# Grouping of turns and weighing in the first attention of a fused two-block kernel

**Profile.** The page is one execution under the profiler, slowest core; times in us unless marked ns, Lnnn a source line. Parts: engine busy times, 40 slices in busy tenths (PEclk is TensorE's granted clock), DMA queues, the critical chain, the costliest instruction groups (busy, mean ns, idle before and its releaser), DMA issues.

```text
span 1562.8 us, 22036 instructions
## 1 busy us (share of the span) xinstructions
PE 1490.4 (95%) x8808; PEld 1243.7 (80%) x8808; DVE 789.1 (50%) x1499; ACT 671.4 (43%) x1105; POOL 556.9 (36%) x488
## 2 busy tenths in 40 slices
PE   6999999999989999999999999999998988999997
PEld 5898988888868878888788987666787866777776
DVE  2868267274486324451476313777424445545433
ACT  6333334332433342214540224777523524777752
POOL 2534233323335374446333233333522341131241
PEclk9999999999999999999999999999998998999998
DMA  6533324234211145443212120200111120001011
GB/s 217 176 108 110 118 71 135 81 106 136 56 54 55 55 161 187 137 134 109 95 55 79 41 79 0 75 21 21 32 53 55 54 64 4 18 13 32 28 55 54
DMA packets 134918, 122.48 MB, mean 78 GB/s; under 512 B 17844, under 2 KB 130624, under 8 KB 134816
## 3 DMA queue, kind: packets, MB, share of 16 engines
q1 hardware_dynamic: 134702, 121.04, 24.7%
q10 hardware_dynamic: 114, 0.03, 0.0%
HBM read 116.60 MB, written 2.10 MB: 76 GB/s over the span
## 4 chain that ended last, share of the span: by engine, by line
PE 83%; DVE 11%; ACT 2%; issue 2%; DMA 0%; POOL 0%; SPq 0%; DVEq 0%; ACTq 0%
PE ps L2172 10%; PE ps L2174 10%; PE ps L2173 10%; PE ps L2674 3%; PE ps L2233 3%; PE ps L2495 3%; PE ps L2663 3%; PE ps L2486 3%; PE ps L2393 3%; PE ps L2392 3%; PE ps L2394 2%; PE ps L2261 2%; DVE q_two L1478 2%; PE ps L2164 2%; PE ps L2651 2%
## 5 line engine op out<-in xcount | busy, mean ns | idle before, releaser
L1233 POOL TENSOR_TENSOR w_lo<-raw,w_hi 128x512 fp32r<-128x512 f32 x320 | 423.3, 1353 | 654.3 <-ACT w_hi L727 643.4
L2172 PE MATMUL ps<-h_hi,w_hi 128*128 128x512 f32 x632 | 252.8, 400 | 7.7 <-DVE u_g L1677 4.3
L2174 PE MATMUL ps<-h_hi,w_lo 128*128 128x512 f32 x632 | 247.0, 391 | 0.0
L2173 PE MATMUL ps<-h_lo,w_hi 128*128 128x512 f32 x632 | 246.9, 391 | 0.0
L727 ACT ACTIVATE w_hi<-raw 128x2048 fp32r<-128x2048 f32 (+1 forms) x77 | 145.5, 1890 | 126.7 <-PE ps L2174 52.0
L2172 PEld LDWEIGHTS ps<-h_hi,w_hi 128*128 128x128 f32 x632 | 119.3, 189 | 36.3 <-issue 11.5
L2174 PEld LDWEIGHTS ps<-h_hi,w_lo 128*128 128x128 f32 x632 | 119.1, 188 | 25.6
L2173 PEld LDWEIGHTS ps<-h_lo,w_hi 128*128 128x128 f32 x632 | 119.4, 189 | 23.4 <-issue 0.2
L2060 DVE CUSTOM_DVE_ANT_0 prob_b<-ps,no_mask 128x768 f32<-128x768 f32 x64 | 61.2, 957 | 72.6 <-PE ps L2653 71.3
L2164 PE MATMUL ps<-w_hi,h_hi 128*128 128x256 f32 x256 | 73.6, 287 | 0.0
L2165 PE MATMUL ps<-w_lo,h_hi 128*128 128x256 f32 x256 | 72.4, 283 | 0.0
(11 more groups left out here) (459 smaller groups left out, 3549.1 us busy)
## 6 DMA issues: line engine op xcount, KB each, us to landing
raw<-in_w_in_dram SPq DMA_DIRECT2D x32, 1024.0 KB
raw<-in_ada_w_dram SPq DMA_DIRECT2D x12, 1024.0 KB
raw<-in_a_w_in_dram SPq DMA_DIRECT2D x10, 1024.0 KB
raw<-in_w_in_dram SPq DMA_DIRECT2D x16, 512.0 KB
ada_strip<-in_ada_w_dram SPq DMA_DIRECT2D x7, 1024.0 KB, 6.3
ada_half<-in_ada_w_dram SPq DMA_DIRECT2D x10, 512.0 KB, 3.6
raw<-in_b_w_in_dram SPq DMA_DIRECT2D x5, 1024.0 KB
raw<-in_w_proj_a_dram SPq DMA_DIRECT2D x4, 1024.0 KB
```

The costliest lines, as they stand in the source:

```text
L1233: last = nc.gpsimd.tensor_tensor(w_lo[:, ph.w(s), p], raw[:, s % 2, p], w_hi[:, ph.w(s), p].bitcast(F32), ALU.subtract)
L2172: mm(ps[:, j, :], wh[:, k, c], xh[:, k, :], start=(k == 0), stop=False)
L2173: mm(ps[:, j, :], wh[:, k, c], xl[:, k, :], start=False, stop=False)
L2174: last = mm(ps[:, j, :], wl[:, k, c], xh[:, k, :], start=False, stop=(k == KT - 1))
```

**Timings so far.**

- time, median of 3 runs: 1564.2 us
- the profiled execution's own time: 1564.62 us
- its span in the trace: 1562.8 us, 22036 instructions
- PE (TensorE matmul) busy: 1490.4 us, 95%
- PEld (TensorE weight load) busy: 1243.7 us, 80%
- DVE (VectorE) busy: 789.1 us, 50%
- ACT (ScalarE) busy: 671.4 us, 43%
- POOL (GpSimd) busy: 556.9 us, 36%
- chain that ended last: PE 83%, DVE 11%, ACT 2%, issue 2%

**Computes.**

```python
def block(i):                       # BLK = 128 queries, 3 * BLK local keys, C = 256 context keys
    ...
    s_loc = jnp.einsum('bqhgd,bkhd->bhgqk', qs, ks).astype(jnp.float32) * scale
    s_loc = jnp.where(valid, s_loc, NEG_INF)
    s_ctx = jnp.einsum('bqhgd,bkhd->bhgqk', qs, kc).astype(jnp.float32) * scale
    sink = jnp.broadcast_to(sink_logit[None, :, :, None, None], s_loc.shape[:-1] + (1,))
    p = jax.nn.softmax(jnp.concatenate([s_loc, s_ctx, sink], axis=-1), axis=-1).astype(dt)
    n_loc = 3 * BLK
    return (jnp.einsum('bhgqk,bkhd->bqhgd', p[..., :n_loc], vs)
            + jnp.einsum('bhgqk,bkhd->bqhgd', p[..., n_loc:-1], vc))
...
y = (o * jax.nn.silu(g)) @ w_o
```

**Patch.** All key blocks of a quad are turned before any is weighed. The first two turns come ahead of the scores of head 2, the others between the scores of heads 2 and 3, and all the weighing of the quad follows in one group, ahead of the next quad's first scores. The turns go round three banks (4, 5 and 7), the outputs have bank 6 alone, and there are five buffers of turned probabilities (the fifth has another place in the last key head). ScalarE and VectorE copy the quad's blocks early in the iteration.

```diff
@@ -207,7 +207,9 @@
         prob = [at(f"prob{n}", [P, PROB], F32, b + 4 * PROB * i) for n, (b, i) in enumerate(
             [(r_h + 24 * KB, 0), (r_h + 24 * KB, 1), (r_h + 24 * KB, 2), (r_w + 8 * KB, 0), (r_w + 8 * KB, 1),
              (r_w + 8 * KB, 2), (r_w + 24 * KB, 0), (r_w + 24 * KB, 1)])]
-        pT = [at(f"pT{n}", [P, S], F32, r_tmp + 2 * KB * n) for n in range(4)]
+        pT = [at(f"pT{n}", [P, S], F32, b) for n, b in enumerate(
+            [r_tmp + 2 * KB * i for i in range(4)] + [r_yb + 12 * KB, r_h + 8 * KB])]
+        TURN_A = (4, 5, 7)
         A_QUADS = A_KV * (NC + NT)
         m_neg = at("m_neg", [P, 4 * A_QUADS], F32, r_s + 16 * KB + 4 * PROB)
         p_sum = at("p_sum", [P, 4 * A_QUADS], F32, r_s + 16 * KB + 4 * PROB + 384)
@@ -537,6 +539,11 @@
         BLOCKS = [[(g, b) for b in quad_blocks(i)] for g, i in QUADS]
         FIRST = [sum(len(b) for b in BLOCKS[:x]) for x in range(A_QUADS + 1)]
 
+        def turned_a(x, c):
+
+            b = c - FIRST[x]
+            return pT[b + (b == 4 and x >= (A_KV - 1) * (NC + NT))]
+
         def key_parts(k, i):
 
             n, lo = P * len(quad_blocks(i)), max(i - 1, NC) * P
@@ -1050,14 +1057,15 @@
                 nc.scalar.activation(p, p, ACT.Exp, bias=m_neg[:, u:u + 1], scale=-1.0,
                                      accum_out=p_sum[:, u:u + 1]).then_inc(s_aexp, 1)
 
-            def a_even(c):
+            def a_even(x, c):
                 act.wait_ge(s_atr, c + 1)
-                if c >= 4:
-                    act.wait_ge(s_apv, c - 3)
-                nc.scalar.activation(pT[c % 4][:, :], ps[:, 4, :], ACT.Copy).then_inc(s_aph, 1)
+                if x:
+                    act.wait_ge(s_apv, FIRST[x])
+                nc.scalar.activation(turned_a(x, c)[:, :], ps[:, TURN_A[c % 3], :], ACT.Copy).then_inc(s_aph, 1)
 
             def a_split(g):
                 act.wait_ge(s_akl, A_KV)
+                act.wait_ge(s_apv, FIRST[(A_KV - 1) * (NC + NT)])
                 act.wait_ge(s_aout, (NC + NT) * (g + 1))
                 for k in (2 * g, 2 * g + 1):
                     nc.scalar.activation(a_hi(k), q_all[:, k, :], ACT.Copy).then_inc(s_agh, 1)
@@ -1065,8 +1073,8 @@
             for x in range(A_QUADS + 1):
                 even = [c for c in range(FIRST[x - 1], FIRST[x]) if c % 2 == 0] if x else []
                 for h in range(A_GROUP):
-                    if h in (0, 2, 3) and even:
-                        a_even(even.pop(0))
+                    for c in even[:1] if h == 0 else even[1:] if h == 1 else []:
+                        a_even(x - 1, c)
                     if x < A_QUADS:
                         a_exp(x, h)
                 if x < A_QUADS:
@@ -1885,11 +1893,11 @@
                     v.tensor_tensor_reduce(out=out, in0=src, in1=mask_a[:, 0:n], scale=-float(A_HD) ** -0.5, scalar=sink,
                                            op0=ALU.add, op1=ALU.min, accum_out=low).then_inc(s_amax, 1)
 
-            def a_odd(c):
+            def a_odd(x, c):
                 dve.wait_ge(s_atr, c + 1)
-                if c >= 4:
-                    dve.wait_ge(s_apv, c - 3)
-                v.tensor_copy(pT[c % 4][:, :], ps[:, 5, :]).then_inc(s_apl, 1)
+                if x:
+                    dve.wait_ge(s_apv, FIRST[x])
+                v.tensor_copy(turned_a(x, c)[:, :], ps[:, TURN_A[c % 3], :]).then_inc(s_apl, 1)
 
             def a_inverse(x):
                 u = 4 * x
@@ -1901,7 +1909,7 @@
                 dve.wait_ge(s_apv, FIRST[x + 1])
                 gate = g_ctx[:, 2 * g:2 * g + 2, i * P:(i + 1) * P] if i < NC else g_lat[:, 2 * g:2 * g + 2, (i - NC) * P:(i - NC + 1) * P]
                 dve.wait_ge(s_arow, x + 1)
-                bank = ps[:, 6 + x % 2, :].rearrange("p (a m q) -> p a m q", a=2, m=2)
+                bank = ps[:, 6, :].rearrange("p (a m q) -> p a m q", a=2, m=2)
                 link(v.tensor_tensor(o_gated[x % 2][:, :, :], bank[:, 0], gate, ALU.mult))
                 v.tensor_tensor(q_all[:, 2 * g:2 * g + 2, i * P:(i + 1) * P], bank[:, 1], o_gated[x % 2][:, :, :],
                                 ALU.mult).then_inc(s_aout, 1)
@@ -1914,14 +1922,15 @@
             for x in range(A_QUADS + 1):
                 odd = [c for c in range(FIRST[x - 1], FIRST[x]) if c % 2] if x else []
                 if odd:
-                    a_odd(odd.pop(0))
-                for h in range(2, A_GROUP):
-                    if x < A_QUADS:
-                        a_max(x, h)
+                    a_odd(x - 1, odd.pop(0))
+                if x < A_QUADS:
+                    a_max(x, 2)
+                for c in odd:
+                    a_odd(x - 1, c)
                 if x:
                     a_inverse(x - 1)
-                for c in odd:
-                    a_odd(c)
+                if x < A_QUADS:
+                    a_max(x, 3)
                 for h in range(2):
                     if x + 1 < A_QUADS:
                         a_max(x + 1, h)
@@ -2479,46 +2488,45 @@
                 b = c - FIRST[x]
                 if b == 0:
                     pe.wait_ge(s_aexp, 4 * x + 4)
-                if c >= 2:
-                    pe.wait_ge(s_apl if c % 2 else s_aph, c // 2)
+                if c >= 3:
+                    pe.wait_ge(s_aph if c % 2 else s_apl, (c - 3) // 2 + 1)
                 for h in range(A_GROUP):
-                    o = ps[:, 4 + c % 2, h % 2 * C + h // 2 * P:h % 2 * C + h // 2 * P + P]
+                    o = ps[:, TURN_A[c % 3], h % 2 * C + h // 2 * P:h % 2 * C + h // 2 * P + P]
                     last = nc.tensor.transpose(o, prob[(4 * x + h) % 8][:, b * P:(b + 1) * P], ident[:, :])
                 last.then_inc(s_atr, 1)
 
             def a_weigh(x, c):
                 g, b = BLOCKS[x][c - FIRST[x]]
-                if c == FIRST[x] and x >= 2:
-                    pe.wait_ge(s_aout, x - 1)
+                if c == FIRST[x] and x:
+                    pe.wait_ge(s_aout, x)
                 pe.wait_ge(s_apl if c % 2 else s_aph, c // 2 + 1)
                 for half in range(2):
-                    last = mm(ps[half * A_HD:(half + 1) * A_HD, 6 + x % 2, 0:C], va[:, b, g * A_HD:(g + 1) * A_HD],
-                              pT[c % 4][:, half * C:(half + 1) * C], start=(c == FIRST[x]), stop=(c == FIRST[x + 1] - 1))
+                    last = mm(ps[half * A_HD:(half + 1) * A_HD, 6, 0:C], va[:, b, g * A_HD:(g + 1) * A_HD],
+                              turned_a(x, c)[:, half * C:(half + 1) * C], start=(c == FIRST[x]), stop=(c == FIRST[x + 1] - 1))
                 last.then_inc(s_apv, 1)
 
 
             a_scores(0, 0)
             a_scores(0, 1)
             for x in range(A_QUADS + 1):
-                steps = [list(range(c, min(c + 2, FIRST[x]))) for c in range(FIRST[x - 1], FIRST[x], 2)] if x else [[]]
-                for n, step in enumerate(steps):
-                    for c in step:
-                        a_turn(x - 1, c)
-                    if n == 0 and x < A_QUADS:
-                        a_scores(x, 2)
-                        a_scores(x, 3)
-                    if n:
-                        for c in steps[n - 1]:
-                            a_weigh(x - 1, c)
+                keys = range(FIRST[x - 1], FIRST[x]) if x else range(0)
+                for c in keys[:2]:
+                    a_turn(x - 1, c)
+                if x < A_QUADS:
+                    a_scores(x, 2)
+                for c in keys[2:]:
+                    a_turn(x - 1, c)
+                if x < A_QUADS:
+                    a_scores(x, 3)
+                for c in keys:
+                    a_weigh(x - 1, c)
                 if x + 1 < A_QUADS:
                     a_scores(x + 1, 0)
                     a_scores(x + 1, 1)
                 if x:
-                    for c in steps[-1]:
-                        a_weigh(x - 1, c)
                     pe.wait_ge(s_abc, x)
                     for m in range(2):
-                        last = nc.tensor.transpose(ps[:, 6 + (x - 1) % 2, C + m * P:C + (m + 1) * P],
+                        last = nc.tensor.transpose(ps[:, 6, C + m * P:C + (m + 1) * P],
                                                    r_bc[(x - 1) % 2][:, 2 * m:2 * m + 2, :].rearrange("p h c -> p (h c)"), ident[:, :])
                     last.then_inc(s_arow, 1)
             pe.wait_ge(s_amax, 4 * A_QUADS)
```

**Forecast.** The prediction took TensorE to set the pace from about 968 to 1118 us. Its terms, 7.2 + 2.5 - 1 = 8.7 us saved, gave a forecast of 1555.5 us, range 1550.5 to 1560.5.

**After the run.** New time over old: 0.9951, so close to no change.

The changed kernel takes 1556.76 us (median of 9 runs, 1553.27 to 1560.51) against 1564.55 us for the kernel before (9 runs beside it): a ratio of 0.9951, 95% interval 0.9941 to 0.996, or about 7.7 us less. The profiled execution is the quickest of the nine, so its span of 1551.4 us flatters the change a little.

The account below looks back on a forecast made before the run.

Parts of the forecast that it names:

- A group costs 0.3 us, and 24 groups less give 7.2 us: Weighing on TensorE: each group costs about 0.3 us; 6 groups less per key head, 24 in all, save 7.2 us.
- The waits for maxima give back about half, 2.5 us: Short quads: of TensorE's 2.9 + 2.1 us waiting for VectorE's maxima, perhaps half returns, 2.5 us; ScalarE blocks the rest.
- Three banks and five buffers keep the copies ahead of TensorE: Turns of the attention stage: three banks and five buffers should keep copies ahead of TensorE; no time set for it.
- The single output bank is emptied well before the next weighing: Weighing outputs: the one output bank is emptied well before the next weighing; no time set for it.
- Scores that part the turns once more cost 1 us: Turns in 16 quads: scores part them once more, costing 1 us, an estimate with no row of its own.
- The forecast reason for a slower kernel: 16 long quads: copies before the fourth and fifth turn stop TensorE some 0.8 us each, 12.8 us, about 1568; slower 0.07.

**Why the total was right and two of its terms were not.**

The main cause of the 7.7 us: TensorE set the pace of this stage, and the new order took away two kinds of its idle time, the gap around each group of weighing (46 groups became 24) and the wait for maxima in the two-block (short) quads. From the second quad's first turn to the output projection the stage fell from 142.0 to 133.4 us. Breaking the groups up again in the changed kernel gave back 3.6 us of that, weighing the short quads late again gave back 4.7, and both together 8.3 of 8.6 us and the whole device time (1564.29 us against 1564.31). In device time the single edits gave back 2.9 and 2.2 us, with runs that spread over several us, so the shares of the two causes rest on the stage's lengths, one trace each.

- **A group costs 0.3 us, and 24 groups less give 7.2 us.** The price was right and the count was off by two: in the kernel before, too, no next scores part the last blocks of the last two quads, so it has 46 groups and not 48, and 22 went. With the copies out of the way, six groups of a key head cost 0.30, 0.58, 0.72 and 0.35 us by quads, 1.95 us or 0.32 each. (0.72 is 7.04 us for the second five-block quad with broken-up weighing less 6.32 with the early copy.) For 22 groups that is 7.1 us gross. The Trainium skill ("TensorEngine Tiling (Array Packing)", Key Properties) says that changing the tiling mode drains the engine. The trace is in keeping with it: behind each group of 64-column weighing the next full-width weight load comes 0.38 or 0.39 us late. No run here separates a drain from other causes of that gap.
- **The waits for maxima give back about half, 2.5 us.** Mis-sized by half. Weighing the short quads ahead of the next scores, alone in the kernel before, took 5.0 us off, and 0.5 of the 5.0 us of these waits was left. The failed step is that ScalarE, busy 17.01 of 20 us there, would hold TensorE up around the context quads: after the change it is busy 17.68 of 20 us, and TensorE 19.98. A busy share below the whole did not bound the stretch.
- **Three banks and five buffers keep the copies ahead of TensorE.** Wrong in one long quad of each key head, and in the short quads. The five-block quad that begins with an odd block leaves its first copy to VectorE, which was behind; TensorE's fourth turn stood still 0.70 us. Moving that one copy ahead of the quad before's products took 2.6 us off the stage. In all eight short quads the weighing of the second block waited for VectorE's copy, 2.6 us of idle weight load together. The kernel before with its short quads weighed early has 1.9 us of the same, so most of that wait comes with the early weighing and not with the new banks.
- **The single output bank is emptied well before the next weighing.** Nearly so. In 7 short quads idle weight load of 2.0 us together is put down to the product that empties the bank, but in the kernel before with early weighing, which has two output banks, 1.1 us in 3 short quads is put down to it as well. With one output bank and the long quads' weighing broken up, the two short quads of a key head take 3.75 and 4.79 us, against 3.72 and 4.72 with two banks, the old copies and the same early weighing. So the bank and the new copies together cost about 0.1 us a key head there; their shares stay open. The changed kernel's first short quad takes 3.92 us: behind one long group its second block waits 0.40 us for VectorE's copy, and 0.29 us where the groups are broken up.
- **Scores that part the turns once more cost 1 us.** Not measured by itself. The changed kernel with broken-up weighing has the long quads at 7.15, 7.78, 7.04 and 5.34 us against 7.00, 7.79, 6.97 and 5.38 before, 0.17 us a key head, or 0.7 us for everything in the new order but grouping.

So the forecast sum of 8.7 us and the stage's measured 8.6 agree by luck, because two errors nearly cancel: 2.5 us too little for the short quads, 2.6 us of a copy wait left out. The forecast reason for a slower kernel, copies that hold up the fourth and fifth turn, was real: 0.7 us in 4 quads, where 0.8 us in 16 were needed.

**What to carry to other kernels.**

Where matmuls of another width interrupt a stream on TensorE, count the interruptions and price them by comparing a short group with a long one in the timeline; then group them, and use the group to fill a known wait. Before relying on banks and buffers, follow each copy's place in its engine's program: a bank is free when the in-order engine comes to the copy, and a round of two engines over an odd number of blocks changes which of them has the first one.

**What the runs showed that was not expected.**

The first quad of the stage runs at a granted clock that differs between executions. In the changed kernel's trace, then in that of the broken-up one, whose first quad has the same instructions (busy time, 5 us each):

```profile
965.00:970.00 5.00, 2.68 (x13) 1.85 (x14) 3.89 (x15) 4.38 (x13) 0.37 (x2) 1.00 0.00 0
970.00:975.00 5.00, 5.00 (x37) 3.92 (x35) 3.60 (x12) 5.00 (x14) 2.58 (x5) 1.00 0.00 0
```

```profile
965.00:970.00 5.00, 2.73 (x15) 1.77 (x13) 3.29 (x12) 4.10 (x10) 0.20 (x1) 1.00 0.00 0
970.00:975.00 5.00, 4.79 (x24) 3.67 (x24) 2.17 (x10) 4.27 (x15) 1.71 (x4) 0.66 0.00 0
```

TensorE had been idle for nearly half of the 5 us before in both. In one the clock stayed at its upper level (2.4 GHz); in the other it fell to 0.66 on average, part of the time at the lower one (1.2 GHz; 0.50 of the upper from 971 to 973 us). The eight weight loads of the first turns took 0.86 and 1.52 us, and the first quad, from its first score after the wait for the output gate to the second quad's turns, 6.67 us (966.62 to 973.29) and 8.28 us (967.26 to 975.54). Of seven traces only the changed kernel's had no such drop, so its stage looks 10.5 us shorter than before from the first score, and 8.6 from the second quad. The Trainium skill ("TensorE: Matmul & The Clock Gate", Part 1) describes a gate that passes either half or all of the clock's pulses; the 0.50 agrees with the half, and the weight loads took not quite twice the time where part of the stretch was slow. Over the nine runs of the changed kernel the mean clock went from 0.981 (1560.51 us) to 0.985 (1553.27 us), so differences of a few us are better read from the stage than from one run's total.
